# Hymba decoder layer on one core: which engine computes the low parts of the weights

### What does this kernel compute?

```python
h = rmsnorm(x, norm_mix_w)
z, xbc, dt, q, k, v = split(h @ w_in)
y_ssd = ssd_mixer(z, xbc, dt, ...)                    # Mamba-2, 16 heads, 4 chunks of 128
y_sb = stick_breaking_attention(q, k, v, sb_norm_w)   # 16 heads of 64, strictly causal
x = x + concat([y_ssd, y_sb]) @ w_out
x = x + memory_cross_attention(rmsnorm(x, norm_mem_w), rmsnorm(mem, norm_memkv_w), ...)
u = causal_dwconv(rmsnorm(x, norm_ffn_w) @ w_up, conv_ffn_w, conv_ffn_b)   # width 3
x = x + (silu(u[:, :2816]) * u[:, 2816:]) @ w_down
out = rmsnorm(x, norm_final_w)
```

### What does the change do?

The instruction that makes a low part on DVE is the same subtraction, with the same three waits (`raw_in`, `w_hi_ok`, `w_used`). It takes POOL's place for 30 of the 81 units: unit 0; the units 17 to 23, one in each of the pairs 1 to 7; and the units 49 to 70, one for each unit of the up projection. POOL keeps the others. Where the work goes from one engine to the other, the one that takes over waits for `w_lo_ok`, so that the semaphore keeps its order.

```diff
+LO_QK = U_QK + 2
+LO_UP = U_UP + 2
...
-            with pool.Fori(0, U_DT // 2) as i:
+            pool.wait_ge(s["w_lo_ok"], 1 + 2)
+            lo_at(1)
+            with pool.Fori(1, U_DT // 2) as i:
...
-            def pair(p, u0, i):
+            def pair(p):
 
                 pool.wait_ge(s["v_hi_ok"], p + 1)
                 pool.tensor_tensor(v_lo[:, :, 0::2, :], v_pair(p), v_hi[:, :, 0::2, :].bitcast(F32),
                                    ALU.subtract).then_inc(s["v_ok"], 1)
-                if u0 is not None:
-                    lo(u0 + 2 * i, u0 % 2, u0 // 2 + 1 + i)
...
+            lo_at(LO_QK - 1)
+            with pool.Fori(0, PAIRS) as i:
+                pair(i)
...
             select(head_rows[:], [[-1, D]], 0.0, ALU.is_ge, HD, HD - 1).then_inc(s["head_rows_ok"], 1)
+            pool.wait_ge(s["w_lo_ok"], U_MV + 1 + 2)
+            lo_at(U_MV + 1)
...
+            pool.wait_ge(s["w_lo_ok"], LO_UP + KF + 2)
+            for u in range(LO_UP + KF, U_ALL):
+                lo_at(u)
...
+            def low(u, parity, cycle):
+                dve.wait_ge(raw_in[parity], 32 * cycle)
+                dve.wait_ge(s["w_hi_ok"], u + 1)
+                dve.wait_ge(s["w_used"], u + 1)
+                minus_hi(w_lo[:, parity], raw[:, parity], w_hi[:, parity]).then_inc(s["w_lo_ok"], 1)
...
+            low(0, 0, 1)
...
                 if not first:
                     probs(p - 1, 1)
+                    low(u0 + 2 * i, u0 % 2, u0 // 2 + 1 + i)
                 softplus(p, 0)
...
+                    low(LO_UP + j + 2 * i, (LO_UP + j) % 2, (LO_UP + j) // 2 + 1 + i)
                     dve.wait_ge(s["up_silu"], n + 1)
```

More of the change, by code:

```diff
@@ L589, in _ @@
             select(head_rows[:], [[-1, D]], 0.0, ALU.is_ge, HD, HD - 1).then_inc(s["head_rows_ok"], 1)
-            assert U_ALL % 2 == 1
-            with pool.Fori(0, (U_ALL - 25) // 2) as i:
+            pool.wait_ge(s["w_lo_ok"], U_MV + 1 + 2)
+            lo_at(U_MV + 1)
+            assert (LO_UP - U_MV - 2) % 2 == 0
+            with pool.Fori(0, (LO_UP - U_MV - 2) // 2) as i:
                 for j in range(2):
-                    u0 = 25 + j
+                    u0 = U_MV + 2 + j
                     lo(u0 + 2 * i, u0 % 2, u0 // 2 + 1 + i)
+            pool.wait_ge(s["w_lo_ok"], LO_UP + KF + 2)
+            for u in range(LO_UP + KF, U_ALL):
+                lo_at(u)
         @block.scalar
@@ L1181, in probs, with pair @@
                     minus_hi(p_lo[:, o:o + w], work[:, e, o:o + w], p_hi[:, o:o + w]).then_inc(s["p_ok"], 1)
-            def pair(p, first=False, last=False):
+            def pair(p, u0=None, i=0, first=False, last=False):
                 if not first:
                     probs(p - 1, 1)
+                    low(u0 + 2 * i, u0 % 2, u0 // 2 + 1 + i)
                 softplus(p, 0)
@@ L1203, in _ @@
             pair(0, first=True)
+            dve.wait_ge(s["w_lo_ok"], LO_QK + 2)
             with dve.Fori(0, 3) as i:
@@ L1206, in _ @@
                 for j in range(2):
-                    pair(1 + j + 2 * i)
+                    pair(1 + j + 2 * i, LO_QK + j, i)
                 step.leave(3)
-            pair(7, last=True)
+            pair(7, U_MV, last=True)
             probs(7, 1)
@@ L1342, in _ @@
             dve.wait_ge(s["row_ok"], 2)
+            dve.wait_ge(s["w_lo_ok"], LO_UP + 2)
             with dve.Fori(0, KF // 2) as i:
```

### What did one profiled run look like?

How to read it: one execution, slowest core, us unless ns; L and a number is a source line. 1 busy time by engine, 2 the same in 40 slices (tenths; PEclk the granted TensorE clock), 3 DMA queues, 4 the chain that set the end, 5 groups by cost and what they waited for, 6 DMA issues and landing times.

```text
span 1185.8 us, 14478 instructions
## 1 busy us (share of the span) xinstructions
PE 1082.0 (91%) x5103; PEld 880.7 (74%) x5103; DVE 646.0 (54%) x817; ACT 537.6 (45%) x728; POOL 417.1 (35%) x129
## 2 busy tenths in 40 slices
PE   5999998888888998698999999999999999979997
PEld 4886876666777777567888887878777777768786
DVE  4442579657777778636421246447777777740002
ACT  5545423367666666454322245345545454521212
POOL 3424545421111222335534341334433343433531
PEclk9999999989999998699999999999999999989999
DMA  6323222311111111213432322133332323122231
GB/s 200 107 73 138 103 80 72 107 36 36 36 36 35 35 35 36 72 52 119 150 106 71 107 76 68 39 103 86 92 99 78 99 78 106 53 71 89 86 110 71
DMA packets 107245, 96.19 MB, mean 81 GB/s; under 512 B 4469, under 2 KB 92873, under 8 KB 106697
## 3 DMA queue, kind: packets, MB, share of 16 engines
q1 hardware_dynamic: 106345, 94.10, 25.4%
q10 hardware_dynamic: 864, 1.60, 0.4%
HBM read 93.55 MB, written 2.13 MB: 81 GB/s over the span
## 4 chain that ended last, share of the span: by engine, by line
PE 35%; DVE 25%; ACT 9%; issue 8%; DVEq 1%; DMA 1%; ACTq 0%; POOL 0%; SPq 0%; POOLq 0%
PE ps L1387 35%; DVE u_acc L1355 10%; DVE s_hi L1170 4%; DVE work L1169 2%; ACT w_hi L608 2%; ACT u_acc L961 1%; DVE u_acc L1363 1%; ACT work L750 1%; DVE s_lo L992 1%; DVE b_lo L992 1%; ACT work L746 1%; ACT L756 1%; DVE q_lo L995 1%; DVE u_pad L1350 1%; DVE p_hi L1180 1%
## 5 line engine op out<-in xcount | busy, mean ns | idle before, releaser
L510 POOL TENSOR_TENSOR w_lo<-w_raw,w_hi 128x2048 fp32r<-128x2048 f32 x80 | 372.1, 4652 | 510.7 <-ACT w_hi L608 482.1
L1387 PE MATMUL ps<-a_hi,w_hi 128*128 128x512 f32 (+1 forms) x648 | 255.2, 394 | 13.2 <-POOL w_lo L510 10.1
L1387 PE MATMUL ps<-a_lo,w_hi 128*128 128x512 f32 (+1 forms) x648 | 252.6, 390 | 0.0
L1387 PE MATMUL ps<-a_hi,w_lo 128*128 128x512 f32 (+1 forms) x648 | 252.5, 390 | 0.0
L608 ACT CAST w_hi<-w_raw 128x2048 fp32r<-128x2048 f32 x80 | 152.5, 1906 | 151.4 <-PE ps L1387 149.8
L1355 DVE SCALAR_TENSOR_TENSOR u_acc<-u_pad,par,u_acc 128x512 f32<-128x512 f32 x88 | 142.0, 1635 | 34.1 <-ACT u_acc L961 27.7
L1387 PEld LDWEIGHTS ps<-a_hi,w_hi 128*128 128x128 f32 (+1 forms) x648 | 121.1, 187 | 45.8 <-issue 17.9
L1387 PEld LDWEIGHTS ps<-a_hi,w_lo 128*128 128x128 f32 (+1 forms) x648 | 121.0, 187 | 26.4
L1387 PEld LDWEIGHTS ps<-a_lo,w_hi 128*128 128x128 f32 (+1 forms) x648 | 121.1, 187 | 25.7 <-issue 0.2
L1387 PE MATMUL ps<-w_hi,ff_hi 128*128 128x512 f32 x176 | 69.7, 396 | 1.1 <-POOL w_lo L510 1.1
L574 POOL TENSOR_TENSOR v_lo<-vx,v_hi 128x512 fp32r<-128x512 f32 x8 | 11.8, 1473 | 166.1 <-ACT v_hi L772 164.2
(11 more groups left out here) (279 smaller groups left out, 2095.0 us busy)
## 6 DMA issues: line engine op xcount, KB each, us to landing
w_raw<-in_w_in SPq DMA_DIRECT2D x44, 512.0 KB, 4.5
w_raw<-in_w_up SPq DMA_DIRECT2D x44, 512.0 KB, 4.7
w_raw<-in_w_down SPq DMA_DIRECT2D x20, 512.0 KB, 4.3
w_raw<-in_w_out SPq DMA_DIRECT2D x16, 512.0 KB, 4.3
seg<-acs_dram SPq DMA_DIRECT2D x4, 1024.0 KB, 7.0
w_raw<-in_w_mv SPq DMA_DIRECT2D x8, 512.0 KB, 4.4
w_raw<-in_w_mk SPq DMA_DIRECT2D x8, 512.0 KB, 4.5
w_raw<-in_w_mq SPq DMA_DIRECT2D x8, 512.0 KB, 4.4
```

The lines of the kernel that those rows point to most:

```text
L510: pool.tensor_tensor(w_lo[:, parity], raw[:, parity], w_hi[:, parity].bitcast(F32), ALU.subtract).then_inc(s["w_lo_ok"], 1)
L1387: return pe.matmul(dst, stationary, moving, start=start, stop=stop, skip_group_check=loose)
```

### How fast was the old version?

| | |
|---|---|
| median of 3 runs | 1187.63 us (1186.0 to 1191.26) |
| span of the profiled execution | 1185.8 us |
| TensorE busy | 1082.0 us, 91% of the span |
| DVE, ACT, POOL busy | 54%, 45%, 35% |

### Faster or slower?

| | before | after |
|---|---|---|
| median | 1186.82 us (1185.74 to 1191.26, 4 runs) | 1132.04 us (1130.85 to 1133.23, 4 runs) |
| span of the profiled execution | 1185.8 us | 1129.1 us |

The account below looks back on a forecast made before the run. Taken as the bound: DVE held by POOL's low parts. Start 4.3, pairs 34.2 and up projection 15.4 sum to 53.9 us off the 1185.8 span, 1131.9; median 1.8 above, say 1134 (1124 to 1152 overall).

Parts of the forecast that it names:

- the rival on the slower side: Whole kernel: long DVE instructions have another cause and stay, every moved low part comes on top; 1240 us, 5 in 100.
- nothing moves: Whole kernel: TensorE's 91% busy time is the bound, so moving work changes nothing; 1187.6 us, 2 in 100.
- the low part is dear: Moved units: a low part takes POOL's 4.65 us on DVE, losing 43 us of the gain; 1177 us, 3 in 100.
- held until POOL is through: Attention pairs: a DVE rounding of 0.43 us takes 4.74 because it cannot run until POOL's low part ends.
- The start: Start of the kernel: scaling x falls from 5.02 to 0.75 us, saving 4.27, counted as 4.3 us.
- The cover of 0.3 us: Start: unit 0's low part on DVE ends at 16.8, 0.3 us before `a_lo` can start at 17.1.
- The pairs: Attention pairs 0 to 7: long roundings go, about 4.31 us a pair, 34.2 us in all; added low parts lie in idle time.
- The period of 25.9 and the room: Attention pairs: the next pair starts after about 25.9 us, TensorE works 25.5 of it, so 0.4 us is in hand.
- The rival of the clock: Attention pairs: TensorE's lowered clock stays and costs 3 us in each of eight pairs, 24 us; 1158 us, 8 in 100.
- The up projection: Up projection: 10.1 us of TensorE waits and 7.0 of lag at the end go, 1.7 lost at unit 49; 15.4 us gained.
- TensorE alone would need 22.23: Up projection: TensorE's own time for two units, 23.48 us less a 1.25 us wait for POOL, sets the new pace.
- The ring of 20.80: Up projection: the ACT and DVE cycle for two units falls from 23.48 to 20.80 us, under TensorE's 22.23.

Follow-up runs that it names:

- e5_pool_writes: Kernel after plus, for 14 up-projection units, two GpSimd memsets of 128x2048 that nothing waits for, VectorE's loop split in two: 1130.00 us.
- e10_pairs_writes: Kernel after plus two GpSimd memsets of 128x2048 that nothing waits for in each of pairs 0 to 6, POOL's loop unrolled: 1143.72 us.
- e1_start: Kernel before with only the edit at the start (unit 0's low part on VectorE): 1183.97 us, ratio 0.9971.
- e2_pairs: Kernel before with only the edit in the attention pairs: 1153.04 us, ratio 0.9706.
- e6_twice: Kernel after with the low part computed twice on VectorE in each of the 22 up-projection units: 1165.18 us.
- e4_pool_reads: Kernel after plus, for 14 up-projection units, a GpSimd 128x2048 subtraction that nothing waits for, VectorE's loop split in two: 1155.53 us.
- e9_pairs_reads: Kernel after plus a GpSimd 128x2048 subtraction that nothing waits for in each of pairs 0 to 6, POOL's loop unrolled: 1151.56 us.

### Why was the prediction right?

**What bounds it.** Right, and now shown rather than inferred from starts and ends: taking POOL's operation away removes the long instructions, and putting one back on which nothing waits restores them in the pairs and in the up projection. (At the start the evidence is the removal alone.) So the engines do not meet at semaphores only, as was said ahead of the prediction: no semaphore ties these instructions together. That the long instructions were not POOL's doing, the rival on the slower side, has fallen. So have the two others that the times decide, that nothing moves and that the low part is dear. The prediction's "held until POOL is through" was right for the taps and the roundings alike, but it took both for one effect; they are two, as `e5_pool_writes` and `e10_pairs_writes` show.

**The low part on DVE.** 2.29 us predicted, a mean of 2285 ns measured for the 30.

**The start.** -4.27 predicted, -4.35 measured at unit 1. That it fits so closely is luck: over all traces unit 1 comes at 25.00 to 25.39 without this edit (three kernels) and at 19.95 to 21.04 with it (ten), 4.5 us apart in the mean. The cover of 0.3 us for `low(0)` was 0.38 (16.62 to 17.00). By time, `e1_start` gives 3.5, with 4.3 inside its interval (2.1 to 4.7).

**The pairs.** -34.2 predicted, -34.8 in the ledger and -34.4 by `e2_pairs`. The period of 25.9 and the room were right: TensorE still waits 0.3 to 0.4 us at the head of a pair. The rival of the clock fell: where the clock had been 0.90, it is 1.00 in the pair that begins at 403.42. Its price had been read from one pair: before, the clock was 1.00 in pairs 1 to 3 and 0.90 to 0.94 in pairs 0, 4, 5 and 6. After, it is 1.00 in pairs 1 to 6, and 0.89 and 0.87 in pairs 0 and 7 (0.92 and 0.77 before). That is under the 0.9 that the prediction had set as a sign of being wrong, but the pairs gave what was predicted all the same.

```profile
403.00:433.00 30.00, 29.30 (x171) 24.85 (x171) 24.01 (x42) 23.12 (x37) 1.45 (x1) 1.00 0.11 35
```

**The up projection.** -15.4 predicted, -19.7 measured: the mechanism was right and one term too small. It is "TensorE alone would need 22.23", made by taking the one wait of 1.25 us from the 23.48 of two units. TensorE needs 21.75, as every two units of the kernel after show. The row of a wait doesn't hold all that it costs, as TensorE's rows of the kernel before at the first wait of the stage show:

```profile
848.86 0.39 PE L1387 MATMUL ps<-a_lo,w_hi 128*128 128x512 f32 x1
849.09 0.39 PE L1387 MATMUL ps<-a_hi,w_lo 128*128 128x512 f32 x1
850.72 0.49 PE L1387 MATMUL ps<-a_hi,w_hi 128*128 128x512 f32 x1 [1.25 <-POOL w_lo L510]
851.05 0.40 PE L1387 MATMUL ps<-a_lo,w_hi 128*128 128x512 f32 x1
```

The wait is counted from the modelled end of the last matmul, 0.39 us behind its start. But matmuls that don't wait start 0.23 us apart, so the next would have started at 849.32: it is 1.40 us late and not 1.25. Then another 0.1 is lost, as the second matmul behind the wait starts 0.33 after the first. With some hundredths more, a wait costs 0.3 us beyond its row: the unit from 861.77 to 874.20 took 12.43 = 10.88 + 1.25 + 0.30. The unit before it took 861.77 - 850.72 = 11.05 us and not 10.88 without any wait in its rows; it pays for the slow start behind the wait, and POOL's low part for the next unit ended only at 861.64. The two make the 0.48 between 22.23 and 21.75. `e6_twice` shows the same error where the answer is known: its 24.91 less its waits of 1.99 and 0.56 is 22.36, which is 21.75 and twice 0.3.

The sum then closes. Read from the last matmul of the units (1036.88 before, 987.34 after), the stage up to there gave 12.5 us. The steady part holds 8 periods of two units, from the first wait at 849.47 to the last at about 1014, so 8 x (23.48 - 21.75) = 13.8 stands where the prediction has the 10.1 of the waits. Unit 49's wait has 1.04 in its row, so it took 1.3 and not 1.7. From the last matmul to the down projection it was 18.09 us before (to 1054.97) and is 10.85 now (to 998.19), so the end gave 7.2, where 7.0 was predicted. 13.8 - 1.3 + 7.2 = 19.7, as measured.

Two smaller errors had no effect. The ring of 20.80 is 20.3 by two runs, both under 21.75. And at the end I had `xT` and `ff_lo` finish together; `xT` took 7.41 us and not 10.16, and TensorE waited 2.17 for `ff_lo`, which came 10.8 us after the last unit, as predicted. The 10.16 of before had been run at half the clock for its first half, behind the wait of 7.79 us (1045 to 1050, columns as above), where the clock is now 1.00 (988.6 to 993):

```profile
1045.00:1050.00 5.00, 4.95 (x23) 4.95 (x24) 4.29 (x1) 1.17 (x2) 4.35 (x1) 0.50 0.00 0
```

**What wasn't in it.** Two losses, 1.3 us ahead of unit 16 and 1.6 ahead of unit 45. At the first, both kernels have TensorE nearly idle for some 5 us and then at a lowered clock. Before, then after (columns as above):

```profile
210.00:215.00 5.00, 1.15 (x8) 1.15 (x9) 5.00 (x2) 1.08 (x1) 5.00 (x2) 0.96 0.18 46
215.00:220.00 5.00, 5.00 (x22) 4.40 (x21) 4.97 (x3) 0.00 (x0) 3.18 (x1) 0.70 0.63 167
```

```profile
205.00:210.00 5.00, 1.04 (x5) 0.92 (x5) 5.00 (x2) 1.30 (x1) 5.00 (x2) 0.84 0.15 26
210.00:215.00 5.00, 5.00 (x20) 4.52 (x20) 5.00 (x2) 0.00 (x0) 3.42 (x1) 0.50 0.69 187
```

Behind the same wait the clock stays at 1.2 GHz for the whole of the next stretch after the change, and for part of it before. The change isn't what decides this. All kernels with the edit at the start have the same program up to there, and in `e4_pool_reads`, whose unit 15 comes at 204.44 (204.40 in the kernel after), the same stretch had

```profile
210.00:215.00 5.00, 5.00 (x24) 4.53 (x23) 5.00 (x2) 0.00 (x0) 3.47 (x1) 0.71 0.69 188
```

From unit 14 to 16 it took 30.7 us in the kernel after, 29.4 in `e4_pool_reads`, `e5_pool_writes` and the kernel before, and 28.1 in `e9_pairs_reads`, where the low stretch lay ahead of the wait (0.66 from 200 to 205, 1.00 from 210 to 215). So the 1.3 us are a difference between executions; what decides the length of the low stretch was not tried. The 1.6 us before unit 45 lie in a stretch whose clock is 0.73 (687 to 692) where it had been 1.00 (725 to 730 before). They come with the edit in the pairs: nine of the ten kernels that have it took 49.9 to 50.1 us from unit 43 to 45, and the tenth (`e4_pool_reads`) and the three without it 48.5.

The median came 2 us under the predicted 1134, and the span 2.8 under 1131.9: 4.3 too few in the up projection, 0.6 in the pairs, 0.1 at the start and 0.7 that came between the other milestones, less these 2.9, make the 2.8. That the total is so near is in part luck, since a term that was too small met two losses that were not foreseen.

**A place that was overlooked.** The wait ahead of unit 16 is the same effect. In the state space part DVE multiplies `seg` by `cb_m` in two instructions a chunk, both inputs in SBUF. In the first chunk the two take 2.36 us together, in the last one 10.51, beside two of POOL's low parts that the change left there, and TensorE waits for them. DVE, POOL and TensorE in the kernel after:

```profile
203.99 10.51 DVE L1115 TENSOR_TENSOR seg<-seg,cb_m 128x1024 f32<-128x1024 f32 x2
202.96 10.45 POOL L514 TENSOR_TENSOR w_lo<-w_raw,w_hi 128x2048 fp32r<-128x2048 f32 x2
209.08 3.14 PE L1404 MATMUL ps<-xdt,seg 128*128 128x128 f32 x13 [3.96 <-DVE seg L1115]
```

The kernel before has the same (10.50 us at 208.76). Nobody tried to move these low parts. In the first chunk it went the other way round: POOL began its low part while DVE's pair of multiplications ran (until 135.39), and took 5.59 us where the median is 4.61.

```profile
133.03 2.36 DVE L1115 TENSOR_TENSOR seg<-seg,cb_m 128x1024 f32<-128x1024 f32 x2
134.26 5.59 POOL L514 TENSOR_TENSOR w_lo<-w_raw,w_hi 128x2048 fp32r<-128x2048 f32 x1 [6.32 <-ACT w_hi L614]
```

### What carries over to other kernels?

When one instruction of a group takes many times its usual time, lay its end beside the ends on the other engines. VectorE and GpSimd held each other here, mostly VectorE by GpSimd, and then the cost of GpSimd's work is paid on VectorE and is found in no row of GpSimd. Look for such instructions in every stage: here the search stopped at three places and missed a fourth. Work that takes 4.65 us on GpSimd and 2.29 on VectorE may gain on both by moving to VectorE, as long as VectorE has idle time there; try that room by doing the work twice. An engine's own time is read where it doesn't wait at all, and not by taking the waits from a period in which it does.

### What did the runs show of the hardware?

- A memset on GpSimd of 128x2048 held a rounding of 128x512 f32 from 0.43 to 1.92 us, and no operation with two inputs from SBUF (taps of 742 to 754 ns beside 28 memsets).
- A subtraction on GpSimd held both: the rounding to 3.74 us, a tap to 3.44.
- A subtraction on GpSimd that began while two-input operations ran on VectorE took 5.59 us where the median is 4.61 (one low part of the kernel after, at 134.26).
- The same subtraction of 128x2048 takes GpSimd 3.60 us if both inputs are one small tensor read again and again, and 4.61 at the median for `w_raw` and `w_hi`; what makes the difference was not tried.
- A wait of TensorE costs 0.3 us more than its row shows (two units with two waits less their rows: 22.36 us, against 21.75 without waits, both at a granted clock of 1.00). Half of it is the last matmul's modelled end, the rest a slower start behind the wait.
